# One weight block loaded as three transfers of 57, 64 and 7 rows, in an encoder layer on eight cores

### Which function is being tuned?

```python
h = rms_norm(x, norm1_g)
q_r, k_r, v_r, g_r, p_in, q_m, gates = split(h @ w_in)          # w_in: 1024 x 7168
o_ret  = retention_branch(q_r, k_r, v_r, g_r, ...) @ w_ret_o    # bidirectional, 4 heads
o_pool = pool_branch(p_in, ...) @ w_pool_o
o_mem  = memory_branch(q_m, rms_norm(mem), w_mem_kv) @ w_mem_o
merged = sigmoid(gates_r) * o_ret + sigmoid(gates_p) * o_pool + sigmoid(gates_m) * o_mem
x = x + merged @ w_out
h = rms_norm(x, norm2_g)
x = x + square(relu(h @ w_ff1)) @ w_ff2                          # w_ff1: 1024 x 4096, w_ff2: 4096 x 1024
return rms_norm(x, final_norm_g)
```

### Which lines change?

Block 60, the first of `ff2` (ring slot 0), is issued as three transfers of 57, 64 and 7 rows, each of whole 8 KB rows, on the same queue and the same semaphore. All three raise the slot's semaphore by 16, so TensorE's count for slot 0 is 32 higher from this block on, which `landings` computes. The other 75 blocks, the data and the arithmetic stay.

```diff
+PARTED, PARTS = STAGES["ff2"][0], (57, 64, 7)
+
+
+def landings(n):
+
+    return sum(len(PARTS) if b == PARTED else 1 for b in range(n % RING, n + 1, RING))
...
                         else:
                             sp.wait_ge(block_used, used_count(old))
 
+                    if n == PARTED:
+                        row = 0
+                        for rows in PARTS:
+                            sp.dma_start(ring[n % RING][row:row + rows, :], stream[n][row:row + rows, :])\
+                                .then_inc(raw_in[n % RING], 16)
+                            row += rows
+                        continue
                     whole = D if n == BLOCKS - 1 else BLOCK
                     sp.dma_start(ring[n % RING][:, 0:whole], stream[n][:, 0:whole]).then_inc(raw_in[n % RING], 16)
...
             def block_in(n):
-                pe.wait_ge(raw_in[n % RING], 16 * (n // RING + 1))
+                pe.wait_ge(raw_in[n % RING], 16 * landings(n))
                 return ring[n % RING]
```

### What did one profiled run look like?

The page is one execution under the profiler, slowest core; times in us unless marked ns, Lnnn a source line. Parts: engine busy times, 40 slices in busy tenths (PEclk is TensorE's granted clock), DMA queues, the critical chain, the costliest instruction groups (busy, mean ns, idle before and its releaser), DMA issues.

```text
span 265.9 us, 3421 instructions; the slowest of 8 cores (261.2 to 265.9 us)
## 1 busy us (share of the span) xinstructions
PE 212.3 (80%) x1190; PEld 117.5 (44%) x1190; DVE 73.0 (27%) x146; ACT 56.8 (21%) x96; POOL 13.2 (5%) x23
## 2 busy tenths in 40 slices
PE   0739989999799999999999879668766566666571
PEld 0628865352796334997873454222212122211120
DVE  0466778844537100231710401101010100000002
ACT  2564626743645241010000001000000000000002
POOL 2102005301000000000100000000000000000001
PEclk9988999999999999999999999999999999999978
DMA  5999999999999999999999999999999999999901
GB/s 145 296 296 364 317 358 325 340 343 333 348 337 304 333 348 330 344 344 348 334 348 342 346 340 344 313 320 351 335 356 318 346 338 349 343 350 343 286 37 39
DMA packets 12808, 83.95 MB, mean 316 GB/s; under 512 B 1572, under 2 KB 1910, under 8 KB 3192
## 3 DMA queue, kind: packets, MB, share of 16 engines
q1 hardware_dynamic: 12648, 83.72, 93.8%
q10 hardware_dynamic: 144, 0.02, 0.1%
HBM read 83.47 MB, written 0.26 MB: 315 GB/s over the span
## 4 chain that ended last, share of the span: by engine, by line
DMA 50%; PE 41%; DVE 3%; issue 2%; ACT 1%; SPq 1%; POOLq 0%; DVEq 0%; ACTq 0%
DMA ring<-in_stream 50%; PE bank L351 13%; PE bank L391 6%; PE bank L392 6%; PE bank L393 5%; PE bank L424 4%; PE bank L480 3%; PE bank L367 2%; PE bank L469 1%; DVE wk_lo L840 1%; ACT wk_hi L673 1%; SPq L295 1%; DVE decay L901 1%; DVE far L899 0%; DVE near L900 0%
## 5 line engine op out<-in xcount | busy, mean ns | idle before, releaser
L351 PE MATMUL bank<-ring,hidT 128*64 128x512 f32 x128 | 32.4, 629 | 17.5 <-DMA ring<-in_stream 17.5
L351 PE MATMUL bank<-ring,h2T 128*64 128x512 f32 x128 | 30.8, 601 | 12.4 <-DMA ring<-in_stream 12.3
L351 PE MATMUL bank<-ring,h_near 128*64 128x512 f32 x160 | 34.9, 593 | 0.0
L351 PEld LDWEIGHTS bank<-ring,hidT 128*64 128x64 f32 x128 | 9.6, 142 | 39.7 <-issue 39.7
L351 PEld LDWEIGHTS bank<-ring,h2T 128*64 128x64 f32 x128 | 9.3, 136 | 30.5 <-issue 30.5
L351 PEld LDWEIGHTS bank<-ring,h_near 128*64 128x64 f32 x160 | 11.3, 137 | 21.8 <-issue 21.6
L391 PE MATMUL bank<-hr_hi,wk_hi 128*128 128x512 f32 x32 | 13.2, 414 | 5.0 <-DVE wk_lo L840 5.0
L1094 DVE TENSOR_SCALAR relu<-bank 128x512 f32<-128x512 f32 x4 | 2.8, 692 | 43.1 <-PE bank L351 43.1
L1115 DVE SCALAR_TENSOR_TENSOR x<-bank,inv_ms,x 128x256 f32<-128x256 f32 x2 | 0.9, 479 | 49.9 <-PE bank L351 49.9
L840 DVE SCALAR_TENSOR_TENSOR wk_lo<-ring,params,wk_hi 128x512 fp32r<-128x512 f32 x16 | 11.5, 750 | 10.3 <-ACT wk_hi L673 9.9
L673 ACT ACTIVATE wk_hi<-ring,params 128x512 fp32r<-128x512 f32 x16 | 11.1, 719 | 14.1 <-PE bank L393 8.1
(11 more groups left out here) (175 smaller groups left out, 297.6 us busy)
## 6 DMA issues: line engine op xcount, KB each, us to landing
ring<-in_stream SPq DMA_DIRECT2D x75, 1024.0 KB, 24.2
x_nat<-in_x_rot SPq DMA_DIRECT2D x4, 512.0 KB, 8.4
mem_nat<-in_mem SPq DMA_DIRECT2D x2, 512.0 KB, 27.1
ring<-in_stream SPq DMA_DIRECT2D x2, 512.0 KB, 28.0
grp<-in_grp SPq DMA_DIRECT2D x1, 256.0 KB, 24.6
out<-y SPq DMA_DIRECT2D x2, 128.0 KB, 1.8
cos<-in_cos_table SPq DMA_DIRECT2D x1, 128.0 KB, 14.3
sin<-in_sin_table SPq DMA_DIRECT2D x1, 128.0 KB, 16.0
```

The lines of the kernel that those rows point to most:

```text
L351: last = pe.matmul(dst[half * TOK:(half + 1) * TOK, :], lhs(k), w[:, c:c + HALF], start=k == 0, stop=k == 2 * count - 1)
```

### How fast was the old version?

| | |
|---|---|
| time, median of 3 runs | 265.6 us (264.47 to 269.08) |
| profiled execution | 267.4 us, its span on the slowest core (core 7) 265.9 us |
| spans of the cores | 261.2 to 265.9 us |
| mean granted TensorE clock | 0.969 to 0.986 |
| TensorE matmuls busy | 212.3 us, 80% of the span |
| VectorE, ScalarE, GpSimd busy | 73.0, 56.8, 13.2 us |
| read from HBM by the core | 83.47 MB, 315 GB/s over the span |
| chain that ended last | DMA 50%, PE 41%, DVE 3%, issue 2% |

### Did it help?

Slower: a run takes 2.8% more time than it did.

The changed kernel takes 272.44 us (median of 4 runs, 271.06 to 277.34) against 266.35 us for the kernel before; the ratio is 1.0276, 95% interval 1.0234 to 1.0317. The forecast direction was right, the size was not: +2.8% instead of +1.1%. One kind of execution, in which the cores of one die show a lower granted clock and take longer (277.34 us here), is in the medians but not in the ratio.

What follows compares the result with a forecast made beforehand. The prediction took the weight stream to bound the kernel. A last landing 2 to 5 us later plus up to 1 us for TensorE's clock summed to about +3 us: 268.6 us, range 264.6 to 272.2.

Steps and rivals of the forecast that it cites:

- What bounds the kernel: Where block 60 arrives: the weight stream bounds, two transfers of 29 us each, last landing at 253.81 us, then 5.33 us of matmuls.
- The deal: Block 60's rows in equal shares only: 57 on three engines, 64 on all, 7 on seven; three engines carry 23 or 24.
- The lag: Sixteen more rows cost three loaded engines 5 to 6 us, never caught up; the last landing moves by 2 to 5 us.
- the bytes stay the same: Weight stream: unchanged bytes, an 8 KB row priced at 0.39 us while all engines run, 0.32 us in the tail.
- The clock: At the end, TensorE starting from a longer wait at the 0.50 clock may add up to 1 us.
- The issues: Two more transfer issues for block 60 cost SyncE nothing, since transfers are issued 29 us ahead.

### Why was the prediction right in direction and too small?

The main cause: cutting the block by rows changes which DMA engines carry which rows, and that costs twice. All 16 engines take 0.55 to 0.60 instead of 0.39 us for a mean 8 KB packet while parts of the block are in flight, for 14 us here, and three engines keep the lag of about 16 extra rows to the end of a stream that sets the kernel's time.

In the packet records of the eight cores the mean time at which an engine finished its part of the stream moved from 252.0 to 254.5 us, +2.5 us: that is the slow stretch, as the bytes are the same. The last engine finished 3.0 us after that mean before and 6.5 us after it now, +3.6 us: that is the lag. Together they are the 6.1 us between the medians. The first was not in the forecast.

- **What bounds the kernel: right.** The weight stream does, before and after. On core 1 the landing that releases the last 16 matmuls came at 254.34 us before and 261.12 us after, +6.8 us, and the core's span grew by the same 6.8 us (264.7 to 271.5).
- **The deal: right.** The forecast supposed equal shares, 57 rows on three engines, 64 on 16, 7 on seven. The packet count rose by exactly 10 = 3 + 16 + 7 - 16, and on core 0 three engines stand apart at the end: their parts of the last half block landed from 258.7 to 260.2 us, those of the other thirteen by 255.6 us. The Trainium skill, page "DMA: Bandwidth & Descriptors", section "Why a DMA increments its semaphore by 16 and not by 1", states this rule; the counts of all row cuts agree with it on the number of engines, and no run here shows which engines they are.
- **The lag: right, and in the middle of its size.** The forecast gave it 2 to 5 us at the last landing; it was 3.6 us. On core 1 the two parts can be followed in the rates. From 200 to 250 us it moved (344 x 20 + 340 x 20 + 333 x 10) = 17.0 MB before and (263 x 20 + 341 x 20 + 338 x 10) = 15.5 MB after. The missing 1.55 MB are 4.6 us at 338 GB/s, but by 200 us it had 0.46 MB, 1.4 us, more than before, so 3.2 us remain; the other 3.6 us of its 6.8 are the longer tail with most engines idle. Cuts of the block run on one chip separate the two as well: with 56, 64 and 8 rows (at most 9 an engine) the last engine trailed the mean by 2.4 us, with 64, 57 and 7 rows (23 or 24 on three engines) by 6.5, and with 19, 96 and 13 rows (26 on one engine, 18 too many) by 7.1 us. In the last case that engine ran alone at 25 to 29 GB/s for 6 us at the end, and the kernel took 1.0245 times as long: 40 us of stream do not heal a lag.
- **The step that failed: "the bytes stay the same", so the stream's rate was taken to stay too.** An 8 KB row was priced at 0.39 us while all engines run. While block 60 came in it was about 0.6 us, for every engine, also those with 4 or 5 rows of it: on core 1 they were already landing rows of block 61 from 207.7 us on, and the last part of block 60 landed at 220.8 us. The rate fell to 215 to 258 GB/s from 200 to 216 us at full DMA share. That term, 2.5 us in the mean of the cores (3.4 if one counts that the kernel after was 0.3 MB ahead at 200 us), stood nowhere in the forecast's sum of +3 us (a lag of 2 to 5 us and up to 1 us for the clock). It is most of the 3.1 us by which the forecast's sum fell short. Outside the stretch the price of 0.39 us held.
- **Where the slow stretch comes from.** Not from the uneven shares: with 56, 64 and 8 rows, at most 9 an engine, it lasted about 8 us and the kernel took 1.0124 times as long; with 64 and 64, or 112 and 16 rows, exactly 8 an engine, it was there as well (213 and 221 GB/s at 204 to 208 us), and the kernel took about 1% longer where no core's clock was low. Not from the number of transfers: cut by columns into two transfers of all 128 rows, the block came at 338 GB/s and the kernel was unchanged (1.001, interval 0.9965 to 1.0055). Not from the row at which the 64 rows start: with 64, 57 and 7 rows it was as long (13 to 17 us, by core). What all slow cuts have in common is a transfer of fewer than 128 rows. Long shares stretch it: 14 us with three engines at 23 or 24 rows.
- **The clock: no cost, on one core a gain.** The forecast allowed 1 us for a slower TensorE at the end. The wait for block 60 did bring the granted clock down, to 0.70 to 0.85 in 4 us steps on core 1, but before block 75 it was back at 1.00, and the last 16 matmuls took 3.67 us on that core before and after. Only core 7 of the kernel before, its slowest, had started them at 0.50 and taken 5.33 us; in the kernel after it too took 3.67 us. So in the two profiled executions that core's span grew by 4.2 us, though its landing moved by 5.9. That the slow clock fell on the slowest core in the profile before is luck.
- **The issues: not free, but without effect.** The forecast held that the two extra issues cost SyncE nothing. SyncE was in fact held, up to 7.3 us in one issue on core 1, but the DMA share stayed at 0.99 to 1.02 from 200 to 250 us, so no engine ran dry by it.
- **What stays open** is the way by which the other deal slows all engines. The Trainium skill, page "DMA: Bandwidth & Descriptors", section "The descriptor swizzle", says that in a transfer of 128 partitions each engine writes the partitions of one SBUF port. That a cut by rows breaks this match and a cut by columns keeps it would fit all six runs, but no run shows ports, and a cause on the side of HBM was not tried apart. The cut by columns also halved the packets to 4 KB, and it ran on another chip than the two chips of the five other row cuts. Each run was compared with the kernel before on its own chip, but no row cut was tried on the chip of the cut by columns.

### What carries over to other kernels?

Where a stream of transfers sets the time, keep every transfer in the shape in which the engines share it evenly and identically, here all 128 rows; if a block must be cut, cut it by columns. Before changing the rows of a transfer, divide: 57 = 3 x 19 means three engines with 19 rows each, and their lag stays to the end. Read the DMA share and the GB/s together: full share at two thirds of the rate means that every packet has become slower, and a count of the small closing packets tells how many engines a transfer had.

### What did the runs show of the hardware that was not expected?

One block of 76 dealt otherwise slowed the packets on every core, for 8 KB to a mean of 0.55 to 0.60 us, by core, against 0.39 us otherwise. The medians, by core, were 0.54 to 0.60 us against 0.31. On core 1 the single packets show that all engines were slow.

After it the engines went above the usual rate for a few microseconds, 381 GB/s here and 414 to 420 with 64 and 64 rows, against 340 in the stream, so part of a short slow stretch is given back.

SyncE is held while it issues, and from the time of the issue, not of the slow stretch: on core 1 the first long one (2.9 us) began at 181.7 us, 18 us before the rate fell. Of the transfers issued from 180 us on in the changed kernel (minimum, median and longest issue in ns, first and last start):

```profile
L306 SPq DMA_DIRECT2D ring<-in_stream x15: 327/344/7265, 185.4 to 237.5; - x15
```

```profile
DMA to landing us min/median/max: 24.9/36.9/38.3
```

One issue took 7.27 us instead of 0.33, and the median way from issue to landing grew from some 29 to 37 us. The holds go with the number of pieces that one engine is given, not with slow packets. The longest issue from 150 to 224 us was, by core, 5.7 to 8.5 us with 57, 64 and 7 rows, 4.6 to 10.1 us with 64, 57 and 7, and 3.7 to 6.6 us with 19, 96 and 13; it was at most 1.9 us with 56, 64 and 8 rows, 0.6 us with 64 and 64 and 1.4 us with 112 and 16, all three with a slow stretch. With the cut by columns, which has no slow stretch but 16 pieces of 4 KB for each engine, it was up to 3.5 us, and in the kernel before at most 0.7 us. That a queue of limited length on the loaded engines does this is likely and not shown.
